# The last head's output gate products moved beside the gate row chain of an mLSTM block

## What was changed

The last head's first stage makes only its xm and z products (8 in place of 12). Its four o products run in the second stage on TensorE, with the rest of the gate work put between their steps: the last gate logits, the transposes of the convolution's tails, the turning of the gate rows, and the cell's entry (first samples and first chunk). VectorE and ScalarE get their weight splits, evictions, sigmoids and gating passes between the operations of the gate chain; the stores of ga follow, and the first head's state loads wait for the last of them, because their buffers lie where two silu(z) tiles lie. The log and exp table set is loaded after the sigmoids. The reload of the residual (x1T) moves from ahead of the third chunk to the last two sample sequences of the first head. Several buffers move to other addresses. In the first layer, the loads of sinks and gate biases are issued later, and one denominator step comes after the second softmax and not after the third.

```diff
+    def last_head(h):
+
+        return h == MH - 1
+
+    def dense(h):
+
+        return 8 if last_head(h) else 12
+
+    def step_of(h, j):
+
+        return divmod(j, dense(h) // 4)
+
     def p1_source(h, j):
-        if j < 12:
-            off = (0, INNER, 2 * INNER)[j % 3] + P * (j // 3)
-            return w_in1[:, :, bass.ds(off + MD * h, P)], KT
-        w = a[("mlstm_wv", "mlstm_wq", "mlstm_wk")[(j - 12) // 2]][0]
+        F = dense(h)
+        if j < F or j >= F + 6:
+            t, kind = step_of(h, j) if j < F else (j - F - 6, 2)
+            return w_in1[:, :, bass.ds((0, INNER, 2 * INNER)[kind] + P * t + MD * h, P)], KT
+        w = a[("mlstm_wv", "mlstm_wq", "mlstm_wk")[(j - F) // 2]][0]
         c = 256 * (j % 2)
         src = w[bass.ds(h, 1)].rearrange("a (k p) n -> p (a k) n", p=P)
...
+    OB = [st[0], st[1], st[2], xc[1]]
+
+    def og_weights(i):
+        q = slot1(MH - 1, HS - 4 + i).mod(NSLOT)
+        return wraw[q], whi[q], wlo[q]
+
+    def og_pe(pe, i, mid):
+
+        if i >= 2:
+            pe.wait_ge(sem("ow_lo"), i - 1)
+            pe.wait_ge(sem("og_in"), i - 1)
+        elif i == 1:
+            pe.wait_ge(sem("k_ev"), 1)
+        H, L = (w[:, :].rearrange("p (k m) -> p k m", k=KT) for w in og_weights(i)[1:])
+        for kk in range(KT):
+            for t, (w, x) in enumerate(((H, h1h), (H, h1l), (L, h1h))):
+                for g in range(3):
+                    last = pe.matmul(ps[i % 2][:, g, 0:GRP], w[:, kk, :], x[:, kk, g * GRP:(g + 1) * GRP],
+                                     start=(kk == 0 and t == 0), stop=(kk == KT - 1 and t == 2))
+            if kk in mid:
+                mid[kk]()
+        last.then_inc(sem("og_full"), 1)
+
+    def og_high(act, i):
+
+        raw, high, low = og_weights(i)
+        if i == 3:
+            act.wait_ge(sem("og_full"), 1)
+        act.activation(high[:, :], raw[:, :], ACT.Copy).then_inc(sem("ow_hi"), 1)
+
+    def og_low(dve, i):
+
+        raw, high, low = og_weights(i)
+        dve.wait_ge(sem("ow_hi"), i - 1)
+        dve.tensor_tensor(low[:, :], raw[:, :], high[:, :].bitcast(F32), ALU.subtract).then_inc(sem("ow_lo"), 1)
+
+    def og_evict(dve, i):
+
+        dve.wait_ge(sem("og_full"), i + 1)
+        if i == 2:
+            dve.wait_ge(sem("k_out"), 16)
+        scaled(dve, v3(OB[i][:, 0, :]), i % 2, 0, 3).then_inc(sem("og_in"), 1)
+
+    def og_sigmoid(act, i):
+
+        act.wait_ge(sem("og_in"), i + 1)
+        act.activation(OB[i][:, 0, :], OB[i][:, 0, :], ACT.Sigmoid).then_inc(sem("og_sig"), 1)
+
+    def og_gate(dve, i):
+
+        dve.wait_ge(sem("og_sig"), i + 1)
+        dve.scalar_tensor_tensor(OB[i][:, 0, :], OB[i][:, 0, :], hnorm_h[:, i:i + 1], gate_z(MH - 1, i), ALU.mult, ALU.mult)\
+            .then_inc(sem("og_done"), 1)
+
+    def og_store(sp, i):
+
+        sp.wait_ge(sem("og_done"), i + 1)
+        sp.dma_start(ga_d[4 * (MH - 1) + i], OB[i][:, 0, :]).then_inc(sem("og_out" if i < 3 else "og_last"), 16)
...
+        sp.wait_ge(sem("orow_done"), 4)
         sp.dma_start(o["prompt_conv"][0, 0], orow[0:3, :]).then_inc(sem("orow_out"), 16)
         sp.dma_start(o["sample_conv"][0].rearrange("b w c -> (b w) c"), orow[3:27, :]).then_inc(sem("orow_out"), 16)
-        samp_load(sp, 0)
+        sp.wait_ge(sem("orow_out"), 32)
         for c in range(2):
             chunk_load(sp, 0, c)
-            chunk_gates(sp, 0, c)
...
+            og_store(sp, i)
...
+        og_low(dve, 2)
+        dve.wait_ge(sem("gate_mm"), 1)
...
+        og_evict(dve, 0)
...
+        og_low(dve, 3)
...
+        og_evict(dve, 1)
         dve.wait_ge(sem("rs_done"), 2)
         for i in range(3):
             last = dve.tensor_copy(rss[:, NSM * i:NSM * i + NSM].rearrange("r (b t) -> r b t", b=DECB), stok(rs))
         last.then_inc(sem("rss"), 1)
+        og_gate(dve, 0)
...
+        dve.sem_inc(sem("col_ev"), 1)
+        og_gate(dve, 1)
...
+        og_evict(dve, 2)
 
     def gates_act(act):
+        def tail_row(q):
+            act.wait_ge(sem("tail_t"), q + 1)
+            act.activation(orow[:, q * MD:(q + 1) * MD], pm[1][0:27, :], ACT.Copy).then_inc(sem("orow_done"), 1)
+
+        act.activation(v3(st[2][:, 0, :]), ps[1][:, :, 0:GRP], ACT.Copy, scale=MD ** -0.5).then_inc(sem("k_ev"), 1)
+        act.wait_ge(sem("k_ev"), 1)
+        act.dma_start(k_d[4 * MH - 1], st[2][:, 0, :]).then_inc(sem("k_out"), 16)
+        og_high(act, 2)
         act.preload_act_table_set(LOG_EXP)
+        tail_row(0)
+        tail_row(1)
         act.wait_ge(sem("f_abs"), 1)
         act.activation(cb[:, :], cb[:, :], ACT.Exp, scale=-1.0).then_inc(sem("f_exp"), 1)
         act.wait_ge(sem("f_exp"), 1)
         act.activation(cb[:, :], cb[:, :], ACT.Ln, bias=ones[0:MH, 0:1]).then_inc(sem("f_ln"), 1)
+        tail_row(2)
+        og_high(act, 3)
+        tail_row(3)
         act.wait_ge(sem("decay_arg"), 1)
         act.activation(scal[:, 4, :], scal[:, 4, :], ACT.Exp).then_inc(sem("decay"), 1)
         act.wait_ge(sem("exp_args"), 1)
         act.activation(wrow[:, :], wrow[:, :], ACT.Exp).then_inc(sem("w_samp"), 1)
         act.activation(rs[32:32 + MH, :], gi[:, :], ACT.Exp).then_inc(sem("rs_done"), 1)
         act.activation(rs[64:64 + MH, :], mm_[:, :], ACT.Exp, scale=-1.0).then_inc(sem("rs_done"), 1)
+        for i in range(3):
+            og_sigmoid(act, i)
+        act.preload_act_table_set(LOG_EXP)
...
+        def last_gate():
+            pe.wait_ge(sem("k_ev"), 1)
+            for g in range(4):
+                last = pe.matmul(pm[0][32 * g:32 * g + 2 * MH, 0:GSTR], wg[:, 11, :], st[2][:, 0, g * GSTR:(g + 1) * GSTR],
+                                 start=False, stop=False, skip_group_check=True)
+            last.then_inc(sem("gate_mm"), 1)
+
+        def tail(q):
+            def step():
+                pe.wait_ge(sem("orow_done"), q) if q else None
+                for k in range(4):
+                    last = pe.transpose(pm[1][0:27, k * P:(k + 1) * P], ctail[:, 4 * q + k, :], ident[:, :])
+                last.then_inc(sem("tail_t"), 1)
+            return step
+
+        def columns(g):
+            def step():
+                bank = pm[g % 2]
+                if g == 0:
+                    pe.wait_ge(sem("rss"), 1)
+                elif g == 1:
+                    pe.wait_ge(sem("orow_done"), 4)
+                else:
+                    pe.wait_ge(sem("col_ev"), 1)
+                for c in range(4 * g, min(4 * g + 4, NCH)):
+                    src = rs[:, 1:1 + META] if c == 0 else rss[:, :] if c == NCH - 1 else rs[:, 1 + META + P * (c - 1):1 + META + P * c]
+                    n = src.shape[1]
+                    last = pe.transpose(bank[0:n, (c % 4) * P:(c % 4) * P + P], src, ident[:, :])
+                if g == 2:
+                    pe.wait_ge(sem("cell_in"), 16 * 4)
+                    for k in range(4):
+                        last = pe.transpose(bank[:, 2 * P + 32 * k:2 * P + 32 * k + 32], snin[:, k * P:(k + 1) * P], ident[0:32, 0:32])
+                last.then_inc(sem("col_t"), 1)
+            return step
+
+        og_pe(pe, 0, {1: last_gate, 2: tail(0), 4: tail(1), 6: tail(2)})
+        og_pe(pe, 1, {0: tail(3)})
+        enter_samples, samples_taken, enter_first, first_taken, enter_sums = cell_pe(pe, 0, entry=True)
+
+        def samples():
+            pe.wait_ge(sem("og_in"), 3)
+            pe.wait_ge(sem("col_done"), 1)
+            enter_samples()
+
+        og_pe(pe, 2, {3: columns(0), 4: columns(1), 5: columns(2)})
+        og_pe(pe, 3, {1: samples, 4: enter_first, 6: enter_sums})
...
+        if first:
+            og_store(sp, 3)
+            sp.wait_ge(sem("og_last"), 16)
+            sp.wait_ge(sem("og_out"), 48)
         state_load(0)
         state_load(1)
         for j in range(3):
             w_load(j)
-        if first:
-            for k in range(KT):
-                sp.dma_start(x1T[:, k, :], x1T_d[k]).then_inc(sem("x1_back"), 16)
...
+            if first and b >= DECB - 2:
+                for k in range(4 * (b + 2 - DECB), 4 * (b + 3 - DECB)):
+                    sp.dma_start(x1T[:, k, :], x1T_d[k]).then_inc(sem("x1_back"), 16)
...
-            act.wait_ge(sem("orow_out"), 32)
+            og_sigmoid(act, 3)
+            act.preload_act_table_set(LOG_EXP)
+            act.wait_ge(sem("og_out"), 48)
...
             enter_samples()
+            og_gate(dve, 2)
             enter_first()
+            og_evict(dve, 3)
             enter_sums()
+            og_gate(dve, 3)
+            dve.wait_ge(sem("og_out"), 48)
...
-            sp.dma_start(sinkb[:, :], dram(a["swa_sinks"], 0, [[0, P], [1, NH]])).then_inc(sem("sinkb_in"), 16)
-            for r in range(0, P, 32):
-                for f in range(2):
-                    sp.dma_start(brow[r + MH - MH * f:r + 2 * MH - MH * f, :],
-                                 dram(a["mlstm_b_gates"], MH * f, [[1, MH], [1, 1]])).then_inc(sem("brow_in"), 16)
             for kv in range(KVH):
```

(188 more changed lines are left out.)

25 lines of the change are left out of this document (12 added, 13 removed).

## The computation

```python
proj = h @ w_in                                   # (tokens, 3 * 2048)
xm, z, o_pre = proj[..., :M_INNER], proj[..., M_INNER:2 * M_INNER], proj[..., 2 * M_INNER:]
xc = jax.nn.silu(sum(xpad[:, w:w + T] * conv_w[w] for w in range(CONV_WIDTH)) + conv_b)
q, k = xc_h @ wq, (xc_h @ wk) * M_HEAD_DIM ** -0.5
v = xm @ wv                                       # all per head
gates = q @ w_gates[:M_INNER] + k @ w_gates[M_INNER:2 * M_INNER] + v @ w_gates[2 * M_INNER:] + b_gates
i_pre, log_f = gates[..., :M_HEADS], jax.nn.log_sigmoid(gates[..., M_HEADS:])
state, h_cell = mlstm_chunkwise(q, k, v, i_pre, log_f, state)   # stabilised with running maxima
h_out = jax.nn.sigmoid(o_pre) * normalised(h_cell) * head_norm
y = ((h_out + skip * xc) * jax.nn.silu(z)) @ w_out
```

## The kernel as it stood

| | |
|---|---|
| time, median of 3 runs | 2232.66 us (2230.46 to 2239.17) |
| profiled execution | 2239.29 us, span 2237.5 us, mean granted clock 0.966 |
| busy in the span | PE 95%, PEld 83%, DVE 47%, ACT 35%, POOL 26% |
| data moved | 272.18 MB, mean 122 GB/s |

### One profiled run, no edit

The page is one execution under the profiler, slowest core; times in us unless marked ns, Lnnn a source line. Parts: engine busy times, 40 slices in busy tenths (PEclk is TensorE's granted clock), DMA queues, the critical chain, the costliest instruction groups (busy, mean ns, idle before and its releaser), DMA issues. The chain is left out here.

```text
span 2237.5 us, 32527 instructions
## 1 busy us (share of the span) xinstructions
PE 2116.4 (95%) x12833; PEld 1848.3 (83%) x12833; DVE 1055.0 (47%) x1843; ACT 772.3 (35%) x1609; POOL 580.9 (26%) x607
## 2 busy tenths in 40 slices
PE   5999989998999999999999999994999999999999
PEld 4999977777899989998999899983659659659658
DVE  5222246854655403540354035404773773773772
ACT  3114657853333222322232223222441431431441
POOL 3000005642321000100010001001671761760760
PEclk7999988999999999999999999996899999999999
DMA  6541122003542232223222322225876575675583
GB/s 219 74 89 45 38 53 77 1 8 113 163 104 83 87 127 77 79 87 127 78 77 87 127 78 77 87 93 134 263 251 177 168 245 165 186 234 159 185 254 90
DMA packets 321886, 272.18 MB, mean 122 GB/s; under 512 B 57959, under 2 KB 268455, under 8 KB 321652
## 3 DMA queue, kind: packets, MB, share of 16 engines
q1 hardware_dynamic: 307854, 221.58, 33.6%
q10 hardware_dynamic: 13880, 48.52, 6.6%
HBM read 168.89 MB, written 102.11 MB: 121 GB/s over the span
## 5 line engine op out<-in xcount | busy, mean ns | idle before, releaser
L370 ACT ACTIVATE sb_whi<-sb_wraw 128x1024 fp32r<-128x1024 f32 x108 | 114.2, 1059 | 455.2 <-PE ps L391 380.9
L375 DVE TENSOR_TENSOR sb_wlo<-sb_wraw,sb_whi 128x1024 fp32r<-128x1024 f32 x108 | 140.5, 1301 | 270.3 <-ACT sb_whi L370 263.8
L391 PE MATMUL ps<-sb_h1h,sb_whi 128*128 128x358 f32 x1152 | 252.9, 327 | 0.0
L391 PE MATMUL ps<-sb_h1h,sb_wlo 128*128 128x358 f32 x1152 | 252.8, 327 | 0.0
L391 PE MATMUL ps<-sb_h1l,sb_whi 128*128 128x358 f32 x1152 | 251.4, 326 | 0.0
L391 PEld LDWEIGHTS ps<-sb_h1h,sb_whi 128*128 128x128 f32 x1152 | 199.0, 189 | 2.0 <-issue 1.8
L391 PEld LDWEIGHTS ps<-sb_h1l,sb_whi 128*128 128x128 f32 x1152 | 199.2, 189 | 0.0
L391 PEld LDWEIGHTS ps<-sb_h1h,sb_wlo 128*128 128x128 f32 x1152 | 199.1, 189 | 0.0
L1050 POOL COPY sb_ctail<-sb_xr 128x3 f32<-128x3 f32 x16 | 3.0, 188 | 698.2 <-DVE sb_xr L1183 698.2
L391 PE MATMUL ps<-sb_hh,sb_whi 128*128 128x358 f32 x480 | 116.4, 351 | 16.9 <-DVE sb_hl L413 13.7
L1785 PE MATMUL pm<-sb_cst,sb_qs 128*128 128x512 f32 x256 | 129.9, 596 | 0.0
(11 more groups left out here) (402 smaller groups left out, 4702.1 us busy)
## 6 DMA issues: line engine op xcount, KB each, us to landing
sb_scs<-state_mlstm_c SPq DMA_DIRECT2D x32, 1024.0 KB, 5.7
sample_mlstm_c<-sb_scs SPq DMA_DIRECT2D x32, 1024.0 KB, 6.0
sb_wraw<-mlstm_w_in SPq DMA_DIRECT2D x48, 512.0 KB, 3.9
sb_wraw<-swa_w_in SPq DMA_DIRECT2D x20, 512.0 KB, 3.8
scratch_ga<-sb_st ACTq DMA_DIRECT2D x16, 537.0 KB, 3.1
scratch_gb<-sb_st ACTq DMA_DIRECT2D x16, 537.0 KB, 4.3
scratch_v<-sb_st ACTq DMA_DIRECT2D x16, 537.0 KB, 3.1
scratch_q<-sb_st ACTq DMA_DIRECT2D x16, 537.0 KB, 2.9
```

What stands on the lines that cost most here:

```text
L370: act.activation(whi[q][:, :], wraw[q][:, :], ACT.Copy).then_inc(sem("w_hi"), 1)
L375: dve.tensor_tensor(wlo[q][:, :], wraw[q][:, :], whi[q][:, :].bitcast(F32), ALU.subtract)\
L391: last = pe.matmul(ps[s][:, g, 0:GRP], w[:, kk, c * P:(c + 1) * P], x[:, kk, g * GRP:(g + 1) * GRP], start=(kk == 0 and i == 0), stop=(kk ...
```

## Measured

Change in run time: -1.6%.

| | before | after |
|---|---|---|
| median | 2235.91 us (4 runs, 2230.46 to 2240.56) | 2198.43 us (4 runs, 2191.58 to 2200.55) |
| ratio | | 0.9837, 95% interval 0.9818 to 0.9856: faster |
| profiled execution's span | 2237.5 us | 2197.3 us |
| mean granted clock | 0.966 | 0.980 |

The ratio is 36 us of 2236 (32 to 41). The forecast was 2208 us, about 25 us faster, within 2195 to 2225. The time lies in the range, at its fast end.

A forecast was written before the change was run, and what follows sets the result against it. TensorE was taken to bound the kernel up to the change; hole and slow start were worth about 40 us at most, late state loads allowed 15, and 25 was taken between, giving 2208 us, range 2195 to 2225.

The forecast's parts named there:

- Four products are more than the chain needs: Last head's gate stage: four moved products, 48.8 us, exceed the gate chain's 32.4 us, so TensorE should stay busy.
- The first layer's order is worth zero: First layer: its changed queue order was put at zero, give or take 2 us.
- The state loads, only 15 us earlier, hold back the gain: Cell entry: first head's state loads wait for the fourth product's store, issuing about 1540, only 15 us before 1555.35.
- The clock lost after the hole is worth 8 us: The 20 us after the gate-row hole: at clock 0.54, 18.5 us of matmuls need some 10, losing about 8 us.
- The reload of the residual, no longer ahead of the third chunk (the second full one), is worth several us: Cell's chunk loads: the residual reload no longer standing before the third chunk gains several us more.
- Slower, if the turns of rows hold TensorE up and the clock falls: Gate stage: row turns between products drop the clock to 0.50; products take 98 us, not 49; about 2245 us; slower 0.06.

## Looking back

### Why the forecast held, and where its sum was wrong

The change made the kernel 36 us faster (ratio 0.9837, 0.9818 to 0.9856), against a forecast of 25. The main cause is the one that was forecast: the last head's four output gate products, 47.5 us of TensorE work that was needed anyway, now run while the gate rows are made. Before, TensorE was idle for 27.6 of 32.4 us there; after, for 1.8 of 58.1 us. With the first layer left as it was, this part alone is 27 us faster (24 to 30). When the start of the gate chain was put behind the second of the four products, with the same work (two of the tails' transposes moved with it), 14 us of the gain were lost by the medians (2212.83 us for 2198.43) and 18 by the ratios. The forecast of the whole came 11 us short because it put a second cause, the order in the first layer, at zero; that its 25 us lie so near the gate stage's 27 is in part luck, since two of its terms were too large in opposite directions (the clock, and what the late state loads take back).

Point by point:

- **Four products are more than the chain needs.** Right. The gate rows were ready 26.8 us after the start of the last gate logits (1470.27 to 1497.11), although VectorE got evictions and weight splits between the steps, and TensorE turned them at their planned place, at 1499.42, without a wait. Before, they were turned 27.9 us after the logits (1522.31 to 1550.23): the steps of the chain took less time, but began only behind the tails' transposes and the stage change, at 1528.79. The sum's 48.8 us for four products is 1.3 us too long: 12.2 us is one product from its first matmul to its eviction, and they follow each other every 11.87 us.
- **The first layer's order is worth zero.** This step failed most: alone it measured 11 us (7 to 15). Two waits of TensorE went. The first denominator of the attention no longer stands behind the third softmax on VectorE (wait 5.6 us, now 0.7). And SyncE no longer stops at the loads of a sample sequence whose buffer is not free yet, with an output weight behind them in its order; that held ScalarE for 6.3 us and TensorE for 4.8. Both waits stood in the trace of the kernel before. Together with the gate stage's 27 us they make the measured time.
- **The state loads, only 15 us earlier, hold back the gain.** The time was right, the mechanism wrong. They were issued at 1530.11 us in place of 1555.35; 8.9 us of that come from the first layer, so the stage itself brought them 16 us forward. But before, 32.0 us passed from their issue to the first matmul that reads them (1555.35 to 1587.35), so they had slack; after, 18.4 us pass (1530.11 to 1548.55), and TensorE does not wait for them. What the late queue costs is a wait of 3.5 us for the second full chunk, whose loads stand behind them. The stretch from the last gate logits but one to the first full chunk became 32.9 us shorter, and only 2.9 us were given back.
- **The clock lost after the hole is worth 8 us.** Mis-sized. With the hole filled by matmuls of unused result the granted clock was 1.00 in it, and the kernel gained 1.3 us (-1.8 to 4.2), 3.8 us in the stretch behind it less 1.8 us by which the matmuls ran too long: TensorE waits between the cell's first steps, and there the clock fell to 0.50 again. In the changed kernel the cell's entry runs between the steps of the fourth product, at a granted clock of 1.00 (1465 to 1523 us). The Trainium skill, "TensorE: Matmul & The Clock Gate", section "What's actually happening", has the gate at either half or full clock, set by how busy the engine has been; the traces agree, with 0.50 and 1.00; values between are means of stretches that hold both. How much of the stage's gain is this clock was not run apart.
- **The reload of the residual, no longer ahead of the third chunk (the second full one), is worth several us.** Right for the changed kernel, where putting it back costs 7.5 us by the medians and 10 by the ratios, with a wait of 14.4 us for the chunk behind it. No gain of its own shows: in the kernel before with its hole filled, moving the reload changed the stretch up to that chunk from 31.4 to 31.3 us. It keeps the other gain from being given back. The Trainium skill, "DMA: Bandwidth & Descriptors", section "Queues, rings and completion order", says that on each DMA engine descriptors are consumed in ring order; the chunk issued behind eight pieces of the residual, for which TensorE waited, agrees with that.
- **Slower, if the turns of rows hold TensorE up and the clock falls.** It did not come: the granted clock is 1.00 through the products. It is what happens in part when the chain starts late, though: three waits of 6.0, 4.9 and 3.6 us, and a granted clock of 0.69 in one stretch of 15 us; that kernel is still 19 us faster than the one before.

Left open: how the 11 us of the first layer divide between the denominator and the sample loads (the two waits suggest about half each; the parts were not run apart), what the tails' transposes and the shorter stage change give by themselves within the 27 us, and the last 1.3 us of difference between the two traces after the second full chunk, which is less than the 5 to 6 us by which the start of the second layer scatters among traces of the same first-layer code.

### What to carry to other kernels

Where a serial chain on a few partitions stops TensorE, look for products that do not feed the chain and start the chain as early as can be within them; starting it 22 us later cost 14 to 18 us here. Then follow what comes right behind: loads with slack behind a hole have less once the hole is gone (32 us before, 18 us after), and bulk that is not wanted yet should leave its place ahead of what is. In a change with a small second part, read that part's waits as well: here a load that waited for a free buffer held the later loads of its issuer for 12 us, and that stood in the trace as one wait of 4.8 us on TensorE.

### What was not expected of the hardware

Keeping TensorE busy through the hole did not carry its clock over what follows: with the hole filled the granted clock was 1.00 from 1530 to 1555 us and 0.50 from 1560 to 1565 us, after TensorE had been busy for 3.56 and 3.72 us of two stretches of 5 us. In the changed kernel the same happens once for a short time, after the wait of 2.1 us that follows the last product: the granted clock is 0.78 from 1525 to 1530 us and 0.53 from 1530 to 1535 us, and 1.00 right after.
